# The inverse of the last mLSTM head placed behind the first decays on ScalarE, and a weight split ahead of its statistics on VectorE

### Which function is being tuned?

```python
ha, C, n, m = mlstm_chunked(q, k, v, ig + ig_b, fg + fg_b, C0, n0, m0)
ya = head_norm(ha, a_norm_g) * jax.nn.sigmoid(og)      # per head: (h - mean) * rsqrt(var + eps)
...
seg = at[..., :, None] - at[..., None, :]              # differences of the summed log decays
decay = jnp.where(causal, jnp.exp(jnp.where(causal, seg, 0.0)), 0.0)
cb = jnp.einsum('blgn,bsgn->bgls', cc, bc)
M = cb[:, :, None] * decay * dt
y = jnp.einsum('bgels,bsgep->blgep', M, xc)
...
out = jnp.concatenate([ya, yb], axis=-1) @ w_out
```

### What was edited?

On ScalarE, the high-part copies of head 2 (`back("a", AH - 2, y_even)`) move from between the Relu and the Exp passes of `decays(0)` to ahead of them, and `inverse(AH - 1)` moves from ahead of `decays(0)` to behind it. On VectorE, the split of the next weight chunk moves from behind the statistics of head 3 to ahead of them. No operation is added or removed.

```diff
-            def decays(i, between=None):
+            def decays(i):
                 for h in (2 * i, 2 * i + 1):
                     gaps(h)
-                if between is not None:
-                    between()
                 s.settle()
@@
                 s.do(act(bnat[0:NS, 2, g, :], b[0:NS, TP:TP + P], ACT.Copy), mix_act)
-            inverse(AH - 1)
+            back("a", AH - 2, y_even)
             for i in (3, 4):
                 eng.wait_ge(st_out[i], 16)
-            decays(0, lambda: back("a", AH - 2, y_even))
+            decays(0)
+            inverse(AH - 1)
             for i in range(PAIRS):
                 split(place(t + 2 + i, 0)[0] + 3)
@@
             masked_scores(0)
+            split(place(T0 + FILL + 1, 0)[0] + 3)
             statistics("a", AH - 1, AH - 1)
-            split(place(T0 + FILL + 1, 0)[0] + 3)
             normalise("a", AH - 1, AH - 1)
```

### What does the profiler show before the change?

One profiled execution on the slowest core, in us unless ns is written; L12 is line 12 of the kernel. 1 busy time (PEld: TensorE's weight loads), 2 busy tenths in 40 slices (PEclk: granted clock), 3 DMA queues, 4 the chain that ended last, 5 costly groups with the idle time before them and its releaser, 6 DMA issues.

```text
span 1010.5 us, 19184 instructions
## 1 busy us (share of the span) xinstructions
PE 979.3 (97%) x7240; PEld 931.1 (92%) x7240; DVE 752.2 (74%) x1338; ACT 568.3 (56%) x960; POOL 380.8 (38%) x597
## 2 busy tenths in 40 slices
PE   8999999989999999999999999999999999999996
PEld 7998887766799999999999989998989999999995
DVE  6886898986767999984458757777665799998543
ACT  6637676854456666664443465666545666555531
POOL 3112241441115777760016512222311477777101
PEclk9999999999899999999999999999999999999998
DMA  8563554526464554445547637666644454444541
GB/s 306 190 235 125 177 174 158 201 105 196 148 215 167 168 167 167 164 147 195 167 138 232 227 132 219 209 199 206 209 143 168 159 169 167 163 162 164 193 136 47
DMA packets 65260, 177.22 MB, mean 175 GB/s; under 512 B 6080, under 2 KB 24512, under 8 KB 65168
## 3 DMA queue, kind: packets, MB, share of 16 engines
q1 hardware_dynamic: 64880, 174.86, 52.1%
q0 software_dynamic: 288, 1.12, 0.3%
HBM read 154.92 MB, written 21.05 MB: 174 GB/s over the span
## 4 chain that ended last, share of the span: by engine, by line
PE 85%; DVE 8%; ACT 3%; issue 2%; DMA 2%; SPq 1%; DVEq 0%; ACTq 0%
PE bank L823 25%; PE bank L825 24%; PE bank L824 24%; DVE wl L1660 2%; DMA raw<-wts 2%; PE bank L879 1%; ACT wh L1254 1%; PE bank L1192 1%; PE bank L1160 1%; DVE E L2063 1%; PE bank L1122 1%; DVE cy L1787 1%; DVE st L1950 1%; PE bank L891 1%; PE bank L1166 0%
## 5 line engine op out<-in xcount | busy, mean ns | idle before, releaser
L1254 ACT ACTIVATE wh<-raw 128x1024 fp32r<-128x1024 f32 x257 | 270.7, 1057 | 297.0 <-PE bank L825 286.0
L1660 DVE TENSOR_TENSOR wl<-raw,wh 128x1024 fp32r<-128x1024 f32 x257 | 316.0, 1233 | 158.7 <-ACT wh L1254 156.8
L823 PE MATMUL bank<-hH,wh 128*128 128x288 f32 x1160 | 350.4, 302 | 3.9 <-DVE wl L1660 2.1
L824 PE MATMUL bank<-hL,wh 128*128 128x288 f32 x1160 | 342.4, 295 | 0.0
L825 PE MATMUL bank<-hH,wl 128*128 128x288 f32 x1160 | 341.5, 294 | 0.0
L823 PEld LDWEIGHTS bank<-hH,wh 128*128 128x128 f32 x1160 | 218.1, 188 | 7.2 <-DVE wl L1660 2.5
L824 PEld LDWEIGHTS bank<-hL,wh 128*128 128x128 f32 x1160 | 218.3, 188 | 0.8
L825 PEld LDWEIGHTS bank<-hH,wl 128*128 128x128 f32 x1160 | 218.5, 188 | 0.0
L1787 DVE SCALAR_TENSOR_TENSOR cy<-pad,vec,cy 128x304 f32<-128x304 f32 (+1 forms) x212 | 144.4, 682 | 4.5 <-ACT cy L1302 0.6
L2254 POOL COPY pad<-fst 128x16 f32<-128x16 f32 x88 | 94.4, 1077 | 67.4 <-DVE cy L1787 67.4
L823 PE MATMUL bank<-upH,wh 128*128 128x288 f32 x352 | 104.4, 297 | 0.0
(11 more groups left out here) (341 smaller groups left out, 1612.8 us busy)
## 6 DMA issues: line engine op xcount, KB each, us to landing
raw<-wts SPq DMA_DIRECT2D x257, 512.0 KB, 3.3
st<-r_in SPq DMA_DIRECT2D x9, 512.0 KB, 7.3
r_out<-st SPq DMA_DIRECT2D x9, 512.0 KB, 4.5
st<-c_in SPq DMA_DIRECT2D x8, 514.0 KB, 6.6
c_out<-st SPq DMA_DIRECT2D x8, 514.0 KB, 5.1
sts<-h_in SPq DMA_DIRECT2D x12, 256.0 KB, 5.4
h_out<-sts SPq DMA_DIRECT2D x12, 256.0 KB, 2.3
st3r<-r_in SPq DMA_DIRECT2D x4, 512.0 KB, 6.3
```

What stands on the lines that cost most here:

```text
L823: mm(out, h, xh, start=(k == 0), stop=False)
L824: mm(out, h, xl, start=False, stop=False)
L1254: s.do(act(wh[:, c % RING, :], raw[:, c % RING, :], ACT.Copy), hi_ready)
L1660: do(tt(wl[:, c % RING, :], raw[:, c % RING, :], wh[:, c % RING, :].bitcast(F32), ALU.subtract), lo_ready)
```

### How long did it take before?

| | before |
|---|---|
| median of 3 executions | 1012.27 us (1012.10 to 1013.76) |
| profiled execution | 1012.27 us, span 1010.5 us |
| granted TensorE clock, mean | 0.987 |
| TensorE busy | 979.3 us (97%) |
| VectorE busy | 752.2 us (74%) |
| ScalarE busy | 568.3 us (56%) |
| GpSimd busy | 380.8 us (38%) |
| chain that ended last | PE 85%, DVE 8%, ACT 3%, issue 2%, DMA 2% |

### What happened to the run time?

The kernel now needs 0.59% more time.

The changed kernel takes 1017.65 us (median of 5 executions, 1016.62 to 1019.97) against 1012.27 us; the ratio is 1.0059 with a 95% interval of 1.0044 to 1.0075, so about 6 us slower by the ratio (5.4 us by these medians). Over all 30 executions of the changed kernel on record the median is 1019.36 us (1016.38 to 1020.72): the five above came out low. The profiled execution of the changed kernel took 1020.06 us, span 1018.3 us, mean granted clock 0.983 (before: 0.987). It lies in the upper part of that kernel's executions, so its own loss, 7.8 us of span, is more than the median's. The granted clock is given as a share of full speed.

What follows compares the result with a forecast made beforehand. The prediction took a chain through ScalarE's inverse of head 3, not TensorE's own work, as the bound: +3.5 us of delay less about 0.2 given back, 1012.3 + 3.3 = 1015.6 us, range 1014.0 to 1016.8.

Steps and rivals of the forecast that it cites:

- the stretch is bounded by a chain through ScalarE: Around the change: ScalarE's inverse ends at 181.02 us, VectorE normalises for 1.07, idle TensorE starts head 3's transposes at 182.36.
- the work moved ahead of the inverse is 3.5 us: ScalarE before head 3's inverse: Relu 1.65 us, high-part copies 0.76, Exp 1.18, overlaps aside about 3.5; inverse ends near 184.5.
- it is worth nothing to have the first pair's decays earlier: Pair 0's decays, before the change: end at 184.4 us, first used by VectorE at 186.58, so 2.1 us to spare.
- the moved weight split is hidden: VectorE before head 3's statistics: delays the variance (179.55 us) by 1.22 us, perhaps a wait; inverse asks only near 184.1.
- the loss would be the delay, +3.5 us less 0.2 given back, 1015.6 us in all: From TensorE's restart on: nearly all the delay stays, net +3.3 us on 1012.3; chance of slower 0.84.
- the strongest way to no loss: Following pairs: early ScalarE work shortens waits, regaining 3.5 us, ending near 1012.6 us; chance of within 0.2%: 0.12.
- A rival, VectorE slowed by GpSimd: Follow-up forecast, later pairs: excess over 3.5 us comes from slower partners and waits; filled wait stays near 1017.6; no chance given.

### Why was the prediction wrong: its delay was right, the clock behind it was left out?

- **That the stretch is bounded by a chain through ScalarE** (inverse, normalise, transposes of head 3) was right. After the change the inverse ends 3.5 us later (184.52 for 181.02 us) and TensorE restarts 3.5 us later, at 185.85 us instead of 182.36.
- **That the work moved ahead of the inverse is 3.5 us** (0.7 of high-part copies, 1.6 of Relu, 1.2 of Exp) was right: those passes stand in the chain between 180.66 and 184.08 us. With only the copies and the Relu passes ahead of the inverse, TensorE restarted 2.46 us late.
- **That it is worth nothing to have the first pair's decays earlier** was right. In the kernel before they had 2.1 us to spare before VectorE used them; in the changed kernel they end at 184.08 us and VectorE first uses them at 189.65.
- **That the moved weight split is hidden** was right for this change: with the split put back behind the statistics and only ScalarE's order changed the kernel was as slow (ratio 1.0057) as with both (1.0059). The split and its wait made the variance 3.2 us later (182.83 us for 179.63), and ScalarE asked for it at 183.99. It was right only because the inverse was late anyway. With the split moved and ScalarE's order left as it was, ScalarE waits 1.5 us for the variance, and the kernel loses about 5.0 us (ratio 1.0049).
- **That the loss would be the delay, +3.5 us less 0.2 given back, 1015.6 us in all**, is the step that failed. It took TensorE's speed behind the wait as given and had no term for the clock. The measured time was 1017.65 us. While waiting, TensorE sat idle for 4.0 us instead of 0.6, and from 186 to 192 us its granted clock was 0.50 instead of 1.00. The lag grew from 3.5 us at the restart to 6.0 us at the first pair's product; in the profiled execution it came to 7.9 us by the gated FFN. Part of that is further half clock on other work: the eight 128x288 matmuls of the first group norm took 3.75 us against 2.18 before, though those of the second took 3.87 against 4.18. The lag fell back in places, but on balance nothing was given back.
- **That later waits might shorten and win back the delay**, named as the strongest way to no loss, did not happen. With TensorE kept busy through the wait by extra matmuls, the lag was 3.5 us at the first pair (192.36 against 188.88 us), 4.3 at the second, 3.6 at the third and 3.5 at the FFN (315.31 against 311.81).

The cause of the loss is thus in two parts. One is the 3.5 us of ScalarE work put ahead of the inverse that TensorE waits for. The other is TensorE's half clock, which this longer wait brought on. The second was isolated: with 24 matmuls of 288 columns put into that wait, and the rest of the changed kernel left as it was, the clock stayed at 1.00 through the stretch behind it, the whole lag in the trace fell from 7.9 to 3.5 us, and the loss by the ratio fell from 1.0059 [1.0044, 1.0075] to 1.0029 [1.0019, 1.0040], about 6.0 to 2.9 us. The kernel with only the split moved shows the same without any filling: three of its nine executions had a mean granted clock of 0.987 or 0.988 and took 1014.33 to 1015.27 us, the other six had 0.980 to 0.983 and took 1018.27 to 1019.97.

The Trainium skill, page "TensorE: Matmul & The Clock Gate", section "Part 1: The HAM clock gate (the "warmup" mystery)", says that a half-rate clock is the default state and that activity releases it. The trace agrees: half clock (0.50) came with the idle 4.0 us, and the clock stayed at 1.00 where matmuls filled it. The section "Terms" of that page of the Trainium skill puts the cost of such time at its length times the share of the clock that is missing. By that rule the 6.8 us at half clock from 185.5 us are worth an estimate of 3.4 us; the trace shows the lag grow by 2.5 us.

A rival, VectorE slowed by GpSimd, is a smaller part of the loss. VectorE's timeline of the changed kernel, then GpSimd's:

```profile
196.14 2.12 DVE L1659 TENSOR_TENSOR wl<-raw,wh 128x1024 fp32r<-128x1024 f32 x1 [0.62 <-ACT wh L1254]
```

```profile
195.28 1.90 POOL L2402 TENSOR_TENSOR bm<-bst,cst 96x1024 fp32r<-96x1024 f32 x1
```

This weight split took 2.12 us beside GpSimd's product `bm`, while the mean split takes 1.23 us; it ended 1.08 us behind the product's end at 197.18 us. The lag rose to 7.4 us at the second pair and was back at 6.7 at the third, so some 0.7 us of the 7.9 came in there. That part too was gone when the wait at the inverse was filled with matmuls: the same split then came at another moment of GpSimd's work and took 1.29 us (at 193.62 us). So in this trace it hung on the half clock as well, by way of the timing. The Trainium skill, page "SBUF — State Buffer", section "SBUF: two separate sides", names a port pair that VectorE and GpSimd share, which one of them holds for a whole instruction while the other blocks, when a VectorE operation with two SBUF inputs meets a GpSimd operation that reads SBUF; that long split, which has two inputs, fits it.

What stays open: the changed kernel's executions spread from 1016.4 to 1020.7 us with mean granted clocks of 0.982 to 0.986, and no run here shows why one of them lands low or high; the lags above are of one profiled execution each. How the growth from 6.7 to 7.9 us behind the third pair is made up was not taken apart. Nor is it shown why the split moved alone, with an idle time of only 2.26 us, is followed by half clock from the restart on, while 2.84 us of idle (copies and Relu passes ahead of the inverse) is followed by it 2 us later, or why the same wait of 2.46 us ahead of the first group norm is followed by the full clock in the kernel before and by half clock in the changed one.

### What carries over to other kernels?

Before moving small work on a side engine, look for a tiny operation behind it that TensorE waits for: 0.4 us of inverse on 128x3 values carried the whole order of this stretch, and work put ahead of it delayed TensorE in full (3.5 us by all the passes, 2.46 without the Exp). Then ask how long TensorE would sit idle. When a wait grows from 0.6 to several us, look at what the granted clock does behind such waits elsewhere in the same trace and price the slower matmuls too, since here they cost about as much again as the wait. The kernel before already showed it: behind a wait of 2.63 us that ended at 221.32 us its clock averages 0.57 and 0.58 in the two stretches from 222 to 230 us. It also has a wait of 2.46 us, ended at 243.63 us, with the full clock behind it, so for waits of this size the half clock belongs in the range as a chance.

### What did the runs show of the hardware that was not expected?

- A single idle time of 2.3 to 4.0 us in otherwise dense matmul work was followed by half clock within 0 to 2 us of the restart, in all four kernels that had one at the inverse (the changed one; only ScalarE's order changed; only the split moved; only copies and Relu ahead of the inverse). The same wait filled with matmuls was not. Nor is every wait of this size: the kernel before stays at 1.00 behind a wait of 2.46 us that ended at 243.63 us.
- The half clock hit small transposes and products as well: 0.69 us for 0.44 on two 128x128 transposes, 1.06 for 0.63 on two 64x416 matmuls.
- Two changes that each delay the same point do not add: ScalarE's order alone gave 1.0057 and the split alone 1.0049, both together 1.0059. The inverse has to wait for both, and the later one counts.
